# Decoder layer on one core: memory rows moved from the first stage to the rows stage, logits and shared-expert weights moved to the output stage

### What is the reference?

```python
mem_k_p = (mem_prompt @ w_mem_k)                  # 256 memory rows x 1024
mem_v_p = (mem_prompt @ w_mem_v)
# three branches read x @ w_in: stick-breaking attention, gated DeltaNet, attention into the memory
h = layer_norm(DN_ALPHA * x + merged @ w_o, ln1_g, ln1_b)
# mixture of experts over the 520 rows of h
scores = sigmoid(h @ w_router)                    # 64 experts; group-limited top 8
shared = (silu(h @ w_sh_gate) * (h @ w_sh_up)) @ w_sh_down
y = layer_norm(DN_ALPHA * h + routed + shared, ln2_g, ln2_b)
```

### Which lines change?

- `phase_load` no longer loads and turns the memory rows; the small loads, which the stage waits for, are issued between the two first pieces of the input weights.
- `phase_rows` loads the memory rows, turns them on TensorE (16 transposes) and copies them on ScalarE (4 copies). Its stores come ahead of most of the memory weights, and the stage no longer waits for these weights: the matmuls of `phase_sb` that read them do.
- `phase_out` loads the router's and the shared expert's weights after its second x tile, the latter into `OT`, which the branches no longer need, and computes the logits as the turned tiles become ready. The turned tiles now use one pair of PSUM banks instead of two.
- `phase_route` starts with the sigmoid of the logits; its clearing of the gather rows goes from VectorE to GpSimd.

```diff
 def phase_load
+        rows = [(xt[:, t, :], P) for t in range(NT)] + [(xt[0:NB, NT, :], NB)]     # without the two memory tiles
-            for i in range(2):
-                sp.dma_start(g.IW[i], wv[:, :, i * 256:(i + 1) * 256]).then_inc(g.s_iw[i], 16)
-            sp.dma_start(mt[:, :, :], x["mem_prompt"].rearrange("b (t p) d -> p (b t) d", p=P)).then_inc(s_xl[1], 16)
+            sp.dma_start(g.IW[0], wv[:, :, 0:256]).then_inc(g.s_iw[0], 16)
             for dst, src in small:
                 sp.dma_start(dst[:, :], src.partition_broadcast(P)).then_inc(s_small, 16)
...
+            sp.dma_start(g.IW[1], wv[:, :, 256:512]).then_inc(g.s_iw[1], 16)
             sp.wait_ge(s_small, 16 * (len(small) + 2))
 def phase_rows
+        @block.scalar
+        def _(act):
+            quads = lambda b: g.PS[:, b, :].rearrange("p (k m) -> p k m", m=P)
+            act.wait_ge(s_mt, 1)
+            for i, b in enumerate((4, 5)):
+                nc.scalar.activation(g.MT[:, 4 * i:4 * i + 4, 0:P], quads(b), ACT.Copy).then_inc(s_mtc, 1)
+            act.wait_ge(s_mt, 2)
+            for i, b in enumerate((0, 3)):
+                nc.scalar.activation(g.MT[:, 4 * i:4 * i + 4, P:2 * P], quads(b), ACT.Copy).then_inc(s_mtc, 1)
...
             sp.dma_start(cw[:, :], x["conv_w"]).then_inc(s_cw, 16)
+            sp.dma_start(mrow[:, :, :], x["mem_prompt"].rearrange("b (t p) d -> p (b t) d", p=P)).then_inc(s_mr, 16)
-            sp.dma_start(g.WMK[1], wk[:, 4:8, :]).then_inc(s_wm, 16)
-            sp.dma_start(g.WMV, wv).then_inc(s_wm, 16)
...
             sp.wait_ge(s_cp, 8)
-            sp.dma_start(g.WMK[0], wk[:, 0:4, :]).then_inc(s_wm, 16)
             sp.dma_start(y["sb_v_prompt"].rearrange("b (t p) h d -> p (b t) (h d)", p=P), g.VT[:, :, :]).then_inc(s_out, 16)
+            sp.dma_start(g.WMK[0], wk[:, 0:4, :]).then_inc(g.s_wm[0], 16)
...
             sp.dma_start(y["sb_v_sample"].rearrange("b o h d -> b (o h d)"), g.XS[:, 1024:1536]).then_inc(s_out, 16)
-            sp.wait_ge(s_wm, 48)
+            sp.dma_start(g.WMK[1], wk[:, 4:8, :]).then_inc(g.s_wm[1], 16)
+            sp.dma_start(g.WMV, wv).then_inc(g.s_wm[2], 16)
             sp.wait_ge(s_out, 16 * 7)
...
             ins.then_inc(s_ba, 1)
+            pe.wait_ge(s_mr, 16)
+            for m in range(2):
+                for k in range(KC):
+                    ins = nc.tensor.transpose(g.PS[:, 4 + k // 4, (k % 4) * P:(k % 4 + 1) * P] if m == 0 else
+                                              g.PS[:, (0, 3)[k // 4], (k % 4) * P:(k % 4 + 1) * P],
+                                              mrow[:, m, k::KC], g.ident[:, :])
+                ins.then_inc(s_mt, 1)
+                if m == 0:
+                    pe.wait_ge(s_cp, JB)
             pe.wait_ge(s_cw, 16)
 def phase_sb
         memory(n)
+                if n == 0:
+                    pe.wait_ge(g.s_wm[0], 16)
+                if n == 1:
+                    pe.wait_ge(g.s_wm[1], 16)
+                if n == 4:
+                    pe.wait_ge(g.s_wm[2], 16)
 def phase_out
                 sp.dma_start(xr[0:m, t % 2, :], src).then_inc(s_in[t % 2], 16)
+                if t == 1:
+                    sp.dma_start(wr[:, :, :], x["w_router"].rearrange("(p k) n -> p k n", k=KC)).then_inc(s_wr, 16)
+                    for j, w in enumerate((x["w_sh_gate"], x["w_sh_up"])):
+                        sp.dma_start(g.WSG[:, j, :, :], w.rearrange("(p k) f -> p k f", k=KC)).then_inc(s_sw, 16)
+                    sp.dma_start(g.WSD, x["w_sh_down"].rearrange("(p j) n -> p j n", j=2)).then_inc(s_sw, 16)
...
         transposes(t)
-                if t >= 2:
-                    pe.wait_ge(s_cp, t - 1)
+                if t >= 1:
+                    pe.wait_ge(s_cp, t)
...
+            def logits(t):
+                t0, m = tiles[t]
+                pe.wait_ge(s_cp, t + 1)
+                if t == 0:
+                    pe.wait_ge(s_wr, 16)
+                for k in range(KC):
+                    nc.tensor.matmul(g.PS[0:m, 6, t * NE:(t + 1) * NE], g.XT[:, k, t0:t0 + m], wr[:, k, :],
+                                     start=k == 0, stop=k == KC - 1)
             for t in range(5):
                 product(t)
                 if t >= 2:
                     transposes(t - 2)
+            logits(0)
+            logits(1)
             transposes(3)
+            logits(2)
+            logits(3)
             transposes(4)
+            logits(4)
 def phase_route
-            sp.dma_start(wr[:, :, :], x["w_router"].rearrange("(p k) n -> p k n", k=KC)).then_inc(s["w_loaded"], 16)
-            for j, w in enumerate((x["w_sh_gate"], x["w_sh_up"])):
-                sp.dma_start(wgu[:, j, :, :], w.rearrange("(p k) f -> p k f", k=KC)).then_inc(s["sw_loaded"], 16)
-            sp.dma_start(wd[:, :, :], x["w_sh_down"].rearrange("(p j) n -> p j n", j=2)).then_inc(s["sw_loaded"], 16)
...
-            pe.wait_ge(s["w_loaded"], 16)
-            for t, (t0, m) in enumerate(tiles):
-                for k in range(KC):
-                    ins = nc.tensor.matmul(g.PS[0:m, 0, t * NE:(t + 1) * NE], g.XT[:, k, t0:t0 + m], wr[:, k, :],
-                                           start=k == 0, stop=k == KC - 1)
-            ins.then_inc(s["logits_done"], 1)
...
-            pe.wait_ge(s["sw_loaded"], 48)
             for t in range(2):
                 gate_up(t)
             labels()
...
         @block.gpsimd
+            for u in range(NW):
+                pool.memset(g.xg[u][:, :, :], 0.0).then_inc(s["x_zeroed"], 1)
         @block.vector
-            for u in range(NW):
-                V.memset(g.xg[u][:, :, :], 0.0).then_inc(s["x_zeroed"], 1)
```

More of the change, by code:

```diff
@@ L103, in phase_load @@
         ("const_ready", "fills_ready", "block_ones_ready", "x_transposed", "xt_copied"))
-    s_xl = [g.sem(f"x_loaded{i}") for i in range(2 + NT)]
+    s_xl = [g.sem(f"x_loaded{i}") for i in range(1 + NT)]
     s_small = g.sem("small_loaded")
@@ L107, in phase_load @@
         xt = ctx.enter_context(nc.sbuf_tensor("x_rows", [P, NT + 1, D], F32))
[L108 to L112, removed]
+        rows = [(xt[:, t, :], P) for t in range(NT)] + [(xt[0:NB, NT, :], NB)]
+        outs = [g.XT[:, :, t * P:(t + 1) * P] for t in range(NT)] + [g.XT[:, :, SEQ:T]]
+        land = s_xl[1:] + [s_xl[0]]
         block = ctx.enter_context(nc.Block())
@@ L117, in _ @@
             for t in range(NT):
-                sp.dma_start(xt[:, t, :], x["x_prompt"][0, t * P:(t + 1) * P, :]).then_inc(s_xl[2 + t], 16)
+                sp.dma_start(xt[:, t, :], x["x_prompt"][0, t * P:(t + 1) * P, :]).then_inc(s_xl[1 + t], 16)
             sp.dma_start(xt[0:NB, NT, :], x["x_sample"].rearrange("b o d -> (b o) d")).then_inc(s_xl[0], 16)
             wv = x["w_in"].rearrange("(p k) n -> p k n", k=KC)
-            for i in range(2):
-                sp.dma_start(g.IW[i], wv[:, :, i * 256:(i + 1) * 256]).then_inc(g.s_iw[i], 16)
-            sp.dma_start(mt[:, :, :], x["mem_prompt"].rearrange("b (t p) d -> p (b t) d", p=P)).then_inc(s_xl[1], 16)
+            sp.dma_start(g.IW[0], wv[:, :, 0:256]).then_inc(g.s_iw[0], 16)
             small = [(g.A_bc, x["gdn_A_log"]), (g.dt_bc, x["gdn_dt_bias"]), (g.sbb_bc, x["sb_logit_bias"]),
@@ L475, in phase_rows @@
 def phase_rows(nc, g, x, y):
-    s_cw, s_tp, s_cp, s_out, s_ba, s_bac, s_wba, s_wm = (g.sem(n) for n in
-        ("conv_w_loaded", "rows_transposed", "rows_copied", "rows_stored", "ba_done", "ba_copied", "w_ba_loaded", "mem_w_loaded"))
+    s_cw, s_tp, s_cp, s_out, s_ba, s_bac, s_wba, s_mr, s_mt, s_mtc = (g.sem(n) for n in
+        ("conv_w_loaded", "rows_transposed", "rows_copied", "rows_stored", "ba_done", "ba_copied", "w_ba_loaded",
+         "mem_rows_loaded", "mem_rows_turned", "mem_rows_copied"))
     with ExitStack() as ctx:
@@ L482, in phase_rows @@
         krows, crow, cw = sb("k_rows", [P, NT, SBW]), sb("conv_rows", [3, 1536]), sb("conv_w_rows", [4, 1536])
-        wba = sb("w_ba", [P, KC, 16])
+        wba, mrow = sb("w_ba", [P, KC, 16]), sb("mem_rows", [P, 2, D])
         jobs = []
@@ L590, in _ @@
         def _(sp):
+            sp.wait_ge(g.s_wm[2], 16)
             for j, (dst, src) in enumerate(((y["mem_k_prompt"], mk), (y["mem_v_prompt"], g.MV))):
@@ L1659, in phase_out @@
     s_in = [g.sem(f"out_in{i}_loaded") for i in range(4)]
+    s_wr, s_sw = g.sem("out_router_loaded"), g.sem("out_shared_w_loaded")
     tiles = tok_tiles()
@@ L1662, in phase_out @@
         sb = lambda n, sh: ctx.enter_context(nc.sbuf_tensor("out_" + n, sh, F32))
-        W, xr = g.BW, sb("x", [P, 2, D])
+        W, xr, wr = g.BW, sb("x", [P, 2, D]), sb("router", [P, KC, NE])
         gain, shift, stats, agg, rstd = sb("gain", [P, D]), sb("shift", [P, D]), sb("stats", [P, 2, 6]), sb("agg", [P, 2]), sb("rstd", [P, 1])
@@ L1678, in _ @@
                 sp.dma_start(g.h_dram[t0:t0 + m, :], g.H[0:m, t, :]).then_inc(s_st, 16)
+            sp.wait_ge(s_sw, 48)
             sp.wait_ge(s_st, 16 * 5)
@@ L1698, in transposes @@
                 pe.wait_ge(s_h, t + 1)
```

(32 more changed lines are left out.)

### Where does the old version spend its time?

One profiled execution on the slowest core, in us unless ns is written; L12 is line 12 of the kernel. 1 busy time (PEld: TensorE's weight loads), 2 busy tenths in 40 slices (PEclk: granted clock), 3 DMA queues, 4 the chain that ended last, 5 costly groups with the idle time before them and its releaser, 6 DMA issues. The chain is left out here.

```text
span 1838.4 us, 25350 instructions
## 1 busy us (share of the span) xinstructions
PE 1738.0 (95%) x9940; PEld 1328.1 (72%) x9940; DVE 643.9 (35%) x1091; ACT 320.3 (17%) x595; POOL 415.1 (23%) x569
## 2 busy tenths in 40 slices
PE   7999998998889999998998989999999999999958
PEld 6887774556679999887843637777777777777833
DVE  1371003446546664271333653222222222222107
ACT  0000001434532121313001011111111111111111
POOL 3010000110023332000000024544444444443200
PEclk8999998999989999999999789999999999999979
DMA  6676424002010000334221807999999999999647
GB/s 211 197 234 207 139 91 144 12 12 69 23 47 1 7 19 1 81 90 151 79 69 50 345 21 269 362 352 369 364 360 367 368 356 359 352 360 358 262 156 306
DMA packets 106893, 350.16 MB, mean 190 GB/s; under 512 B 17046, under 2 KB 38606, under 8 KB 87741
## 3 DMA queue, kind: packets, MB, share of 16 engines
q1 hardware_dynamic: 86644, 301.37, 45.1%
q0 software_dynamic: 20176, 47.80, 7.3%
HBM read 331.39 MB, written 34.05 MB: 199 GB/s over the span
## 5 line engine op out<-in xcount | busy, mean ns | idle before, releaser
L2204 PE MATMUL PS<-w_gu,moe_xt 128*96 128x128 f32 x2048 | 383.9, 274 | 0.0
L2203 PE MATMUL PS<-moe_xt,w_gu 128*128 128x96 f32 x1920 | 348.2, 263 | 3.9 <-DVE moe_xt L2315 3.9
L2203 PEld LDWEIGHTS PS<-moe_xt,w_gu 128*128 128x128 f32 x1920 | 291.1, 192 | 21.8 <-issue 21.8
L2204 PEld LDWEIGHTS PS<-w_gu,moe_xt 128*96 128x96 f32 x2048 | 254.8, 165 | 0.0
L352 PE MATMUL PS<-XT,in_w 128*128 128x260 f32 x1024 | 229.8, 386 | 2.0 <-PEq L2518 2.0
L2215 PE MATMUL PS<-w_d,moe_ht 128*96 128x512 f32 x512 | 230.4, 593 | 0.4 <-issue 0.4
L352 PEld LDWEIGHTS PS<-XT,in_w 128*128 128x128 f32 x1024 | 194.7, 191 | 36.2 <-issue 6.6
L2122 POOL DMA_INDIRECT rows<-scratch_h,gather_index x180 | 184.0, 1022 | 91.1 <-POOL gather_index L2115 51.5
L2215 PEld LDWEIGHTS PS<-w_d,moe_ht 128*96 128x96 f32 x512 | 78.6, 163 | 103.1 <-issue 103.1
L2321 DVE TENSOR_TENSOR moe_h<-moe_sg,PS 96x128 f32<-96x128 f32 x64 | 18.1, 283 | 349.4 <-ACT moe_sgt L2269 349.4
L2127 POOL DMA_INDIRECT scratch_expert_rows<-moe_y,moe_scol x64 | 61.0, 953 | 294.4 <-DVE moe_xt L2315 170.2
(11 more groups left out here) (442 smaller groups left out, 2081.6 us busy)
## 6 DMA issues: line engine op xcount, KB each, us to landing
w_gu<-in_w_exp_gate SPq DMA_DIRECT2D x64, 1024.0 KB, 9.5
w_gu<-in_w_exp_up SPq DMA_DIRECT2D x64, 1024.0 KB, 12.4
w_d<-in_w_exp_down SPq DMA_DIRECT2D x64, 1024.0 KB, 6.5
in_w<-in_w_in SPq DMA_DIRECT2D x16, 1024.0 KB, 7.1
fin_row<-scratch_expert_rows SPq DMA_DIRECT2D x16, 1024.0 KB, 19.3
OT<-in_cache_sb_k SPq DMA_DIRECT2D x24, 256.0 KB, 3.6
OT<-in_cache_sb_v SPq DMA_DIRECT2D x24, 256.0 KB, 3.0
in_q_spread<-scratch_q POOLq DMA_DIRECT2D x16, 256.0 KB, 4.6
```

What stands on the lines that cost most here:

```text
L2203: nc.tensor.matmul(col_major, WG[w][:, j, k, P:2 * P], xt[b][:, k, :], start=first, stop=False)
L2204: nc.tensor.matmul(row_major, xt[b][:, k, :], WG[w][:, j, k, 0:P], start=False, stop=False)
```

### How fast was the old version?

| what | us |
|---|---|
| median of 3 runs | 1840.32 (1839.0 to 1842.73) |
| the profiled execution's own time, and its span | 1840.18, 1838.4 |
| TensorE matmuls, busy | 1738.0 (95% of the span) |
| TensorE weight loads, busy | 1328.1 |
| VectorE, GpSimd, ScalarE, busy | 643.9, 415.1, 320.3 |

### What did the forecast say?

The prediction took TensorE, busy 95% of the span, to bound the kernel. Start -9.5, rows -2, attention clock -5 and route net -17 us summed to -33.5 us, thus 1807 us, range 1800 to 1816.

### What happened to the run time?

The kernel now needs 1.2% less time.

The changed kernel takes 1817.54 us (median, 1816.55 to 1818.96) beside 1839.83 us for the kernel before (1839.0 to 1842.73): 22.3 us less, a ratio of 0.9877 with a 95% interval of 0.986 to 0.9894 (19.5 to 25.8 us). The profiled execution itself took 1816.55 us, its span is 1814.9 us beside 1838.4.

A forecast was written before the change was run, and what follows sets the result against it.

The forecast's parts named there:

- The direction: Whole kernel: the change makes it faster, chance 0.96; 0.02 within 0.2%, 0.02 slower.
- the route stage: Route: VectorE's chain starts some 16 us earlier, the label copy about 18 us; net -17 us, including +0.7 for the output stage.
- The output stage: Output stage: the moved logits run at full clock, mostly inside waits, and lengthen it by only 0.7 us.
- mostly inside waits: Output stage: most logits were to run at full clock while TensorE waits anyway.
- only the last tile's eight: Output stage: only the eight logit matmuls of the last tile come after everything else, +0.7 us.
- The clock in the attention: Attention start: a pause cut from 5.0 to about 1.2 us keeps the clock full, first scores 2.42 us; -5 us.
- The first stage: Start of the kernel: memory rows leave the stage, so the projections begin earlier than 23.65 us; about -9.5 us.
- the start at 14 us: First stage: with only small loads left behind one megabyte of weights, the projections start at 14 us.
- The rows stage itself: Rows stage: its wait for transfers goes, 16 turns add about 2 us, end near 302.4; -2 us.
- The strongest way to no gain: Expert loop: transfers over 90% busy might stretch, 0.55 us on each of 64 experts giving 1842 us; held unlikely.
- The likelier misses: First stage and clock: small loads landing later and a clock that falls all the same, worth 3 to 8 us.

### Why was the prediction right or wrong?

**The main cause.** The change made the kernel 22.3 us faster (1839.83 to 1817.54), by two parts that add up within the noise. With the change in the output and route stages alone the kernel was 10.8 us faster, with that of the first stage, the rows stage and the attention alone 9.9 us.

In the first of these parts the cause is TensorE's clock. Before, the logits stood behind two waits of 4.0 and 4.2 us, at the end of the output stage and at the start of the route stage, and ran at a granted clock of 0.50 in 15.72 us; VectorE's chain in the route stage waited for them. With the router's and the shared expert's weights loaded early and the logits left in place, the second wait was gone, but the logits still took 15.69 us, and the kernel was only 2.1 us faster than before (1837.44 us). With the same early weights and useless transposes that kept TensorE busy up to the logits, they took 8.32 us at a clock of 1.00, and the kernel was 10.2 us faster (1829.03 us), within the noise as much as moving the logits brings (10.8). In the second part most is the start: the projections no longer wait until the memory rows have been loaded, turned and copied, and begin at 17.01 instead of 23.65 us, 6.6 us earlier; the rows stage gave 2.1 us and the attention 1.4.

**The direction and the route stage: right.** The prediction took 17.7 us from the route stage (a net 17 with 0.7 added to the output stage); 17.6 us came (96.0 to 78.4 us), and the expert loop was not stretched: from its first matmul to the end it is 733.0 us in both. That the logits run faster in the output stage because the clock is full there was right for four of the five tiles; the last tile's ran at 0.50. That this term was met so closely holds some luck: relative to the start of the stage the chain began 15.0 us earlier, not 16, and the label copy came 16.8 us earlier, not 18; 0.9 us was gained behind it.

**The sum: wrong by 11 us.** 33.5 us were forecast and 22.3 measured, 1807 against 1817.54 us, above the range. Three terms were mis-sized, by about 3 to 4 us each:

- *The output stage, +0.7 us forecast, +4.3 measured.* The step that failed was that the logits would run "mostly inside waits", with "only the last tile's eight" behind everything. The only wait to hide them in was 4.0 us, and the logits of the four full tiles take 7.4 us, all ahead of the last tile's transposes: h of that tile was ready at 996.6 us, its transposes began at 999.6, 3.0 us late. The last tile's eight matmuls are 16 records in the trace (80 for five tiles in the kernel before) and took 1.88 us at a clock of 0.50, not 0.7. The same +4.3 us came when only the output and route stages were changed.
- *The clock in the attention, -5 us forecast, -1.4 measured by the first cumulation.* The prediction expected that a pause of 1.2 us before the attention would leave the clock at full, since one of 1.5 us before the rows stage had left it at 0.99; that step failed. The pause did shrink, from 5.01 to 1.03 us, but the clock fell all the same, 1.9 us into the attention. Just ahead of the pause stood not the dense matmuls that precede the other one, but 12 transposes of four rows; behind it scores, and then a second pause of 1.42 us. With useless full transposes ahead of the attention and in the second pause the clock stayed at 1.00, and the distance from the start of the attention to its first cumulation fell from 17.4 to 13.1 us (18.8 before the change). So what the half clock costs there was sized about right, and the condition for it was wrong. Which of the thin work and the two pauses matters was not taken apart.
- *The first stage, -9.5 us forecast, -6.6 measured.* The step that failed was the start at 14 us. The prediction named what remained, the small loads behind a megabyte of weights, but left only about 1 us for them after VectorE's last copy. The wait for the last of them ended the stage at 17.0 us, 4.2 us after that copy. Issued by ScalarE from the start of the stage, the same loads let the projections start at 14.88 us.

The rows stage itself was sized right: -2 us forecast, -2.1 measured, with 2.06 us for the 16 turns as forecast. The strongest way to no gain, a slower expert loop, did not come. The likelier misses that the prediction named, a clock that falls all the same and late small loads, came both: together they cost 6.5 us, inside the 3 to 8 that the prediction gave them, and it was the output stage's 3.6 us, which it had not foreseen, that took the sum above the range.

### What carries over to other kernels?

Before work is moved out of a stretch at half clock, look at what TensorE does just ahead of it: here, with the weights loaded early, useless transposes ahead of the logits bought about 8 us, and the kernel was then as fast (1829.03 us) as with the logits moved (1828.7). Work that is moved into "waits" must be counted in records of the trace and set against the idle time there, row by row. And when the load that ended a stage is removed, another may end it: here it was the small loads behind it in the same queue, 4.2 us after the last copy.

### What did the hardware show beyond that?

- The clock can fall while TensorE hardly pauses. In the changed kernel it fell to 0.50 at about 1000.6 us, behind the logits of four tiles and the thin transposes of the last (8 rows); TensorE's row is full for the 10 us before, and a pause of 0.31 us begins only as the clock falls. The two levels that rows show, 1.00 and 0.50, agree with the Trainium skill (TensorE: Matmul & The Clock Gate, Part 1), which knows a full and a half rate; that page puts the fall down to idleness, and here the row shows hardly any.
- A busy engine did not always get its clock back. With the router's weights loaded early and the logits left in the route stage, the logits, with 64 columns each, kept TensorE's row full from 1009 to 1023 us, and the clock stayed at 0.50; in the gate products that follow, of 512 columns, it was back at 1.00 some 2.4 us after their start. With useless transposes ahead of them the same logits began at 1.00 and stayed there.
- Beside the clearing of the gather rows, now on GpSimd, VectorE's small preparations take longer. The first cast takes 1.36 us instead of 0.12, and the chain starts only when these are done, 2.2 us after ScalarE's last sigmoid (first a line of the kernel before, then the changed kernel):

```profile
1013.53 0.12 DVE L1940 CAST over_rows<-rt_toki 128x40 f32<-128x40 int32 x1
...
1004.32 2.86 POOL L1956 MEMSET rows<- 128x768 f32 x4
1004.41 1.36 DVE L1973 CAST over_rows<-rt_toki 128x40 f32<-128x40 int32 x1 [7.83 <-POOL rt_toki L1954]
...
1005.10 0.20 ACT L1926 ACTIVATE rt_SC<-PS 8x64 f32<-8x64 f32 x1
```

  The slow instructions end in three groups, at 1005.77, 1006.51 and 1007.23 us, each within 0.07 us behind the end of one of the four clearings (1005.73, 1006.44 and 1007.18). The Trainium skill (SBUF — State Buffer, Terms) says that VectorE and GpSimd share a pair of SBUF ports and that the loser waits for the whole instruction; the trace agrees, but no run moved the clearing alone.
